# Turning normalised tiles by DMA instead of on TensorE, and a new order on ScalarE and GpSimd, in a hybrid decoder layer

### What is the reference?

```python
def layer(x, ...):
    h = rmsnorm(x, norm1_g)
    z = h @ w_in                      # 1024 -> 1536
    zx, zg, zp = z[..., :512], z[..., 512:1024], z[..., 1024:]
    xc, new_lru_buf = causal_dwconv(zx, lru_buf, lru_conv_w, lru_conv_b)      # 4 taps
    hl, h_last = rg_lru(xc, h0, ...)  # gates by 64x64 blocks, a = exp(..), sqrt(1 - a*a), linear scan
    lru_out = hl * gelu(zg)
    pool_out, new_pool_buf = pool_mixer(zp, pool_buf, pool_w, pool_scale, start)
    x = x + concatenate([lru_out, pool_out]) @ w_out
    h2 = rmsnorm(x, norm2_g)
    uc, new_ffn_buf = causal_dwconv(h2 @ ffn_up, ffn_buf, ffn_conv_w, ffn_conv_b)  # 3 taps, 6144 wide
    return x + (gelu(uc[..., :3072]) * uc[..., 3072:]) @ ffn_down, ...
```

### Which lines change?

Tiles 8 to 16 of the first norm are turned by a transposing DMA on SyncE's queue into H, with two new semaphores; TensorE's transposes, their banks and ScalarE's copies of these tiles go. Their order among SyncE's loads and spills is new. Exp and sqrt of segment 0 on ScalarE and its squares on GpSimd move from pass 0 into pass 1. On GpSimd the rstd of tiles 4 and 5 comes ahead of the pooling sums, the FFN state terms come behind the mixing products and squares of pass 4 instead of ahead of them, and the pooling state's copies come later. ScalarE no longer waits for the state terms, and VectorE waits for them later; in each pass VectorE does the gate products (f1) ahead of the tile norms. The load of the FFN state and the first up weights wait for the DMA turns.

```diff
+N1_PE = 8
+def h1_landed(j):
+    return tuple(16 * sum(i % 2 == r for i in range(N1_PE, j + 1)) for r in range(2))
...
+                def turn_n1(j):
+                    q.wait_ge(s["v_n1xn"], j + 1)
+                    e.dma_start_transpose(out=H[:, :, tile_col(j):tile_col(j) + 128], in_=xn1[j % 2]).then_inc(s["h1T%d" % (j % 2)], 16)
...
                 for k in range(NSEG + 1):
-                    if k + 2 < NSEG:
-                        for j in N1_OF[k + 2]:
-                            load_xa(j)
+                    n1 = N1_OF[k + 1] if 0 < k < NSEG - 1 else ()
+                    ahead = N1_OF[k + 2] if k + 2 < NSEG else ()
+                    o = O_OF[k - 1] if k > 0 else ()
+                    left = left_of(k)[1:] if 2 <= k < NSEG else ()
+                    for j in n1[:2]:
+                        turn_n1(j)
+                    for j in ahead[:2]:
+                        load_xa(j)
+                    for j in left:
+                        turn_n2(j)
+                        load_xb(j + 3)
+                    for j in n1[2:]:
+                        turn_n1(j)
+                    for j in ahead[2:]:
+                        load_xa(j)
                     if k == NSEG - 1:
                         q.wait_ge(s["v_n1xn"], NTILES)
-                        q.wait_ge(s["pe_n1"], NTILES)
+                        for r in range(2):
+                            q.wait_ge(s["h1T%d" % r], h1_landed(NTILES - 1)[r])
                         e.dma_start(out=hc.rearrange("p a b c -> p (a b c)"), in_=stffn_d[:, :]).then_inc(s["in_stffn"], 16)
-                    if k > 0:
-                        for j in O_OF[k - 1]:
-                            spill_x1(j)
-                            turn_n2(j)
-                            if j + 3 < NTILES:
-                                load_xb(j + 3)
+                    for j in o:
+                        spill_x1(j)
+                        if j == o[-1] and k < NSEG - 1:
+                            continue
+                        turn_n2(j)
+                        if j + 3 < NTILES:
+                            load_xb(j + 3)
...  GpSimd
+                    if k == 0:
+                        rstd1(n1[0])
+                        rstd1(n1[1])
+                        e.dma_start(out=w_out_bf, in_=w_out_v[:, :, :]).then_inc(s["in_wout"], 16)
+                        q.wait_ge(s["in_stpool"], 16)
+                        e.tensor_copy(out=zps[:, :, :, 0:15], in_=stpool).then_inc(s["p_set"], 1)
+                        e.tensor_copy(out=opool[:, :, 1:17, 0:7], in_=stpool[:, :, :, 8:15]).then_inc(s["p_set"], 1)
+                    if k == 1:
+                        squares(0)
                     half_sums(k)
...
-                        rstd1(n1[0])
-                        rstd1(n1[1])
-                        e.dma_start(out=w_out_bf, in_=w_out_v[:, :, :]).then_inc(s["in_wout"], 16)
-                    if k == NSEG - 1:
-                        state_terms()
                     for j in n1[2:]:
                         rstd1(j)
                     if k > 0:
                         for c in range(4):
                             mix(k - 1, c)
...
+                        squares(k)
+                    if k == NSEG - 1:
+                        state_terms()
                     for j in (o[:-1] if k < NSEG - 1 else o):
                         rstd2(j)
...  TensorE, passes 1 to 4
-                    for j in n1[:1]:
-                        n1_turn(j)
-                    for c in P_ORD[:2]:
+                    for c in P_ORD:
                         w_in_mm(k, 4 + c)
-                    for c in P_ORD[2:]:
-                        w_in_mm(k, 4 + c)
-                    for j in n1[1:2]:
-                        n1_turn(j)
                     for c in P_ORD:
                         pool_mm(k, c)
                     gates_mm(k)
-                    for j in n1[2:3]:
-                        n1_turn(j)
                     for i in range(8, 12):
                         w_in_mm(k, i)
                     w_out_mm(k - 1, o[0])
-                    for j in n1[3:]:
-                        n1_turn(j)
                     w_out_mm(k - 1, o[1])
                     w_out_mm(k - 1, o[2])
...  ScalarE
                         n1_out(n1[2])
                         n1_out(n1[3])
-                        decay(k)
+                        n1_sq(N1_OF[2][0])
+                        n1_sq(N1_OF[2][1])
                         for c in P_ORD:
                             pool_out(k, c)
-                        root(k)
-                    else:
...
+                        continue
+                    if k == 1:
+                        decay(0)
+                    for j in left[1:]:
+                        n2_sq(j)
+                    for c in P_ORD:
+                        zp_out(k, c)
+                    if k == 1:
+                        root(0)
...
-                q.wait_ge(s["p_hc"], 4)
                 up_id(0, 1, 0)
...  VectorE
                         recurrence(k - 1, (2, 3))
+                        f1(k)
                         for j in n1[2:]:
                             n1_xn(j)
-                        f1(k)
...
-                q.wait_ge(s["p_hc"], 4)
                 up_taps(0, 1)
                 up_taps(1, 1)
                 x1_add(o[0])
                 x1_add(o[1])
                 n2_xn(o[0])
+                q.wait_ge(s["p_hc"], 4)
                 up_first(0)
```

More of the change, by code:

```diff
@@ L253, in build_program @@
             continue
-        for j in n1[:1]:
-            number_n1(j)
-        number_zp(k, P_ORD[:2])
-        number_zp(k, P_ORD[2:])
-        for j in n1[1:2]:
-            number_n1(j)
+        number_zp(k, P_ORD)
         number_pool(k)
         number_gates(k)
-        for j in n1[2:3]:
-            number_n1(j)
         number_zg(k, range(4))
         number_wout(o[0])
-        for j in n1[3:]:
-            number_n1(j)
         number_wout(o[1])
@@ L563, in _ @@
                 e.tensor_copy(out=zxs[:, :, :, 0:3], in_=stlc).then_inc(s["p_set"], 1)
-                q.wait_ge(s["in_stpool"], 16)
-                e.tensor_copy(out=zps[:, :, :, 0:15], in_=stpool).then_inc(s["p_set"], 1)
-                e.tensor_copy(out=opool[:, :, 1:17, 0:7], in_=stpool[:, :, :, 8:15]).then_inc(s["p_set"], 1)
                 q.wait_ge(s["a_h1T"], S_TILE)
@@ L634, in gate_mult, with squares @@
                                     op=ALU.mult).then_inc(s["p_gm"], 1)
+                def squares(k):
+                    L = seg_len(k)
+                    for c in range(4):
+                        q.wait_ge(s["a_exp"], 4 * k + c + 1)
+                        if k > 0:
+                            q.wait_ge(s["p_mix"], 4 * (k - 1) + c + 1)
+                            q.wait_ge(s["v_oh"], 4 * (k - 1) + c + 1)
+                        q.wait_ge(s["p_tree"], 6 * (k + 1))
+                        e.tensor_tensor(out=a2[c][:, 0:L], in0=tr[c][:, 0:L], in1=tr[c][:, 0:L], op=ALU.mult).then_inc(s["p_a2"], 1)
                 for k in range(NSEG):
@@ L639, in _ @@
                     left = left_of(k)
-                    L = seg_len(k)
                     if k == NSEG - 1:
                         q.wait_ge(s["v_n1xn"], NTILES)
+                        for r in range(2):
+                            q.wait_ge(s["h1T%d" % r], h1_landed(NTILES - 1)[r])
                         load_up(0)
@@ L775, in w_in_mm @@
                     q.wait_ge(s["in_win%d" % (3 if i in (2, 3) else i // 4)], 16)
-                    q.wait_ge(s["a_h1T"], N1_OF[k][-1] + 1)
+                    last = N1_OF[k][-1]
+                    if last < N1_PE:
+                        q.wait_ge(s["a_h1T"], last + 1)
+                    else:
+                        for r in range(2):
+                            q.wait_ge(s["h1T%d" % r], h1_landed(last)[r])
                     if h:
@@ L946, in n1_sq @@
                     q.wait_ge(s["in_xa%d" % (j % 4)], 16 * (j // 4 + 1))
-                    if j >= 2:
+                    if j >= N1_PE + 2:
+                        q.wait_ge(s["h1T%d" % (j % 2)], h1_landed(j - 2)[j % 2])
+                    elif j >= 2:
                         q.wait_ge(s["pe_n1"], j - 1)
@@ L1070, in _ @@
                         n1_out(n1[3])
-                        decay(k)
+                        n1_sq(N1_OF[2][0])
+                        n1_sq(N1_OF[2][1])
                         for c in P_ORD:
                             pool_out(k, c)
-                        root(k)
-                    else:
[L1076 to L1102, removed]
+                        continue
[7 more added lines that the diff above has]
+                        root(0)
+                    for j in n1[2:]:
+                        n1_sq(j)
+                    for c in P_ORD:
+                        pool_out(k, c)
+                    gates(k)
+                    for c in range(4):
+                        gz_out(k, c)
+                    decay(k)
```

(5 more changed lines are left out.)

### Where does the old version spend its time?

How to read it: one execution, slowest core, us unless ns; L and a number is a source line. 1 busy time by engine, 2 the same in 40 slices (tenths; PEclk the granted TensorE clock), 3 DMA queues, 4 the chain that set the end, 5 groups by cost and what they waited for, 6 DMA issues and landing times.

```text
span 845.7 us, 11595 instructions; the slowest of 8 cores (837.4 to 845.7 us)
## 1 busy us (share of the span) xinstructions
PE 726.2 (86%) x3711; PEld 367.2 (43%) x3762; DVE 508.1 (60%) x760; ACT 380.5 (45%) x626; POOL 297.5 (35%) x316
## 2 busy tenths in 40 slices
PE   1756669497970996999999999999999999999996
PEld 1324234243440443555555555555555444444442
DVE  2452947939690585888888788888888314222222
ACT  3349546575750543555565555556555211111111
POOL 5063424535435342445345344434433401000000
PEclk9979879799995898999999999999999999999998
DMA  9997107324395452550453233124302945333321
GB/s 190 131 255 145 51 28 183 113 62 126 92 189 105 100 149 82 76 75 7 71 75 39 37 51 51 23 27 51 50 1 51 191 102 171 102 108 108 106 101 50
DMA packets 67709, 78.79 MB, mean 93 GB/s; under 512 B 22208, under 2 KB 52288, under 8 KB 67648
## 3 DMA queue, kind: packets, MB, share of 16 engines
q0 software_dynamic: 35728, 24.42, 21.9%
q1 hardware_dynamic: 31920, 53.63, 21.7%
HBM read 78.66 MB, written 19.32 MB: 116 GB/s over the span
## 4 chain that ended last, share of the span: by engine, by line
PE 66%; DMA 10%; issue 8%; DVE 7%; ACT 4%; POOL 4%; SPq 0%; POOLq 0%; DVEq 0%; ACTq 0%
PE ps L851 31%; PE ps L917 21%; PE ps L845 9%; DMA x1s<-sb_arena 3%; DMA sb_arena<-w_in 3%; ACT sb_arena L938 3%; PE ps L780 3%; PE ps L829 2%; DVE sb_arena L1232 2%; DMA sb_H<-sb_arena 1%; POOL sb_H L578 1%; DVE sb_arena L1163 1%; ACT L938 1%; DVE sb_arena L1152 1%; DMA sb_arena<-stffn 1%
## 5 line engine op out<-in xcount | busy, mean ns | idle before, releaser
L1313 DVE SCALAR_TENSOR_TENSOR sb_arena<-ps,sb_vecs,sb_arena 128x832 f32<-128x832 f32 (+4 forms) x384 | 284.6, 773 | 69.9 <-ACT sb_arena L938 59.9
L851 PE MATMUL ps<-sb_H,sb_xa 128*128 128x418 bf16 (+1 forms) x1536 | 276.9, 341 | 6.6 <-DMA sb_H<-sb_arena 6.6
L938 ACT ACTIVATE sb_arena<-ps,sb_vecs 128x832 f32<-128x832 f32 (+6 forms) x184 | 162.5, 892 | 176.5 <-PE ps L851 145.7
L851 PEld LDWEIGHTS ps<-sb_H,sb_xa 128*128 128x128 bf16 x1536 | 150.9, 98 | 130.7 <-issue 9.7
L633 POOL TENSOR_TENSOR sb_arena<-sb_arena 128x832 bf16<-128x832 f32 (+1 forms) x72 | 124.5, 1729 | 203.5 <-ACT sb_arena L938 173.6
L938 ACT ACTIVATE sb_arena<-sb_arena 128x832 f32<-128x832 f32 (+5 forms) x126 | 102.8, 831 | 181.0 <-DVE sb_arena L1368 157.2
L780 PE MATMUL ps<-sb_H,sb_arena 128*128 128x448 bf16 (+4 forms) x478 | 101.2, 373 | 9.4 <-DMA sb_arena<-w_in 3.0
L542 POOL TENSOR_SCALAR sb_stats<-sb_stats 128x1 f32<-128x1 f32 x51 | 15.0, 293 | 219.6 <-ACT sb_arena L938 218.7
L845 PE MATMUL ps<-sb_H,sb_xa 128*128 128x512 bf16 x362 | 82.0, 379 | 1.2
L917 PE MATMUL ps<-sb_arena 128*128 128x512 bf16 x331 | 78.1, 379 | 0.5
L917 PE MATMUL ps<-sb_H,sb_arena 128*128 128x512 bf16 x334 | 77.3, 379 | 0.3
(11 more groups left out here) (84 smaller groups left out, 577.3 us busy)
## 6 DMA issues: line engine op xcount, KB each, us to landing
sb_xa<-ffn_up POOLq DMA_DIRECT2D x24, 512.0 KB, 8.4
x1s<-sb_arena SPq DMA_DIRECT2D x17, 512.0 KB, 5.3
sb_arena<-x1s SPq DMA_DIRECT2D x17, 512.0 KB, 4.4
y<-sb_arena SPq DMA_DIRECT2D x17, 512.0 KB, 2.9
sb_xa<-xp SPq DMA_DIRECT2D x16, 512.0 KB, 7.3
sb_arena<-xp SPq DMA_DIRECT2D x16, 512.0 KB, 5.4
sb_arena<-ffn_down POOLq DMA_DIRECT2D x5, 512.0 KB, 12.1
sb_arena<-w_in POOLq DMA_DIRECT2D x2, 1024.0 KB, 27.7
```

The source lines that it names most:

```text
L851: ins = e.matmul(bk[:, SLOT_AT + n0 * i:SLOT_AT + n0 * i + UP_N[i]], lhsT=wt[:, kc, :], rhs=H[:, kc, c0 + n0 * i:c0 + n0 * i + UP_N[i]], s ...
L938: return e.activation(out=out, in_=in_, func=func, **kw)
L1313: e.scalar_tensor_tensor(out=o_, in0=i_, scalar=vcol(V_FCW, a * 48 + ch), in1=o_, op0=ALU.mult, op1=ALU.add).then_inc(s["v_ut"], 1)
```

### How long did it take before?

| | |
|---|---|
| median of 3 runs | 845.24 us (845.01 to 846.18) |
| the profiled execution, its own time | 847.26 us |
| its span on the slowest core (core 2) | 845.7 us |
| spans of the 8 cores | 837.4 to 845.7 us |
| granted TensorE clock, mean of each core | 0.948 to 0.954 |
| PE busy | 726.2 us (86%) |
| DVE / ACT / POOL busy | 508.1 / 380.5 / 297.5 us |
| PE in the chain that ended last | 66% of the span |
| a transposing DMA of one tile in that chain (at 130.51 us) | 4.80 us |
| passes k = 1, 2, 3, 4 begin on PE at | 70.7, 134.65, 185.46, 229.52 us |

### Faster or slower?

Faster: a run takes 3.7% less time than it did.

The changed kernel takes 814.33 us (median; 813.99 to 814.52) against 845.71 us for the kernel before: a ratio of 0.9628, 95% interval 0.9609 to 0.9646, faster by 31.4 us. In some executions of either kernel the cores of one die show a lower granted clock and take longer (859.85 us in a fourth execution of the changed kernel); they are left out, and where a run has no others, the cores at the usual clock are read. The profiled execution took 814.52 us; its slowest core is core 7, span 813.0 us. The mean granted clock of its cores is 0.958 to 0.965 (0.948 to 0.954 before).

A forecast was written before the change was run, and what follows sets the result against it. Bound: TensorE, saturated in the FFN, so the gain is its waits ahead of that. Terms 9 + 9 + 8 + 16 = 42 us, plus some 1 us for slow matmuls, gave 802 us, between 791 and 815.

The forecast's parts named there:

- The turns of tiles 10 and 13, 9 us each: Passes 1 and 2: transposing DMA ends TensorE's waits of 13.72 and 9.43 us, gate projections run during VectorE's scans; 9 us each.
- hid behind the output projections: SyncE's nine more transposes, 4.80 us each, cause no stop: each has about 10 us of output projections ahead of its reader.
- Another 8 us in pass 1: Pass 1: tile 8's wait goes, and exp and sqrt no longer precede the convolution's copies on ScalarE; scans start earlier, 8 us.
- The last pass, 16 of 22 us: Last pass: mixing ahead of the FFN state terms shortens the output projection's 22.71 us wait; 16 of 22 us gained.
- The stops that came back: Last pass: tile 11's rstd and VectorE's last scans behind the state terms; rest of 22 us returns before the last output projection.
- One more us from TensorE's slow matmuls after the long idle time: Last pass: some 1 us gained on TensorE's matmuls after the long idle time (1.49 us for three, 0.81 elsewhere).
- The other side: Transposes queue behind spills and loads, first projections wait, the FFN state lands later and holds the last scans: 850 us; slower 0.03.

### Why was the prediction right in the whole and off in three of its terms?

Forecast was 802 us in a range of 791 to 815; measured 814.33, 0.7 us inside the edge. That it lies inside is luck as much as judgement, as nearly all the errors go one way.

The largest cause of the 31.4 us is that the turns of the late tiles no longer stand in TensorE's in-order queue: with these turns put back on TensorE (and with them SyncE's order and VectorE's order of gate products and norms) the kernel took 829.9 us, 15.6 more. Second is the order on GpSimd in the last pass: with the FFN state terms alone back ahead of the mixing products it took 825.2 us, 10.9 more. Times of passes below are means over the eight cores of one profiled execution, where no core is named.

- The turns of tiles 10 and 13, 9 us each: right. TensorE had stood 13.7 and 9.4 us for VectorE's normalised tiles, with 8 us of gate projections behind that needed neither. Putting the turns back cost pass 1 8.1 us and pass 2 9.2. The transposing DMAs (4.5 us to landing, the median of all 26 of both norms) hid behind the output projections as said: TensorE waited for none of the first norm's.
- Another 8 us in pass 1, from the wait for tile 8's turn and from exp and sqrt of the first segment leaving ScalarE's pass 0, so that the scans start earlier: this step failed in its size and in its mechanism. Pass 1 shortened by 14.0 us, not 17, and pass 0 grew by 2.9. Tile 8's wait of 7 us did go, but not through the DMA: with the turns back on TensorE, and the new order in pass 0 kept, it was absent on all eight cores. Nor was it the move of exp and sqrt by itself: with exp, sqrt and squares put back alone, pass 1 stayed at 49.8 us (49.3 with them moved). I took an earlier start of the taps for earlier scans: the taps did begin 8.5 us earlier in the pass, and the lead went into waits for ScalarE's copies of the projections and into VectorE instructions that lasted two to three and a half times as long. The reordered rstd, which I gave no price, relieves ScalarE as well: on core 2 its gate activations of segment 0 began at 58.4 us, against 63.9 before and 61.0 with the rstd order alone put back. Only with both undone did pass 1 lengthen, to 54.4 us on cores 4 to 7.
- The rstd order in pass 0: missing from the sum, and it costs. GpSimd's pooling sums used to fill the time before tile 4's sum of squares; now they wait behind the rstd of tiles 4 and 5 and in turn hold those of tiles 6 and 7. With the old order alone the kernel took 810.8 us, 3.6 less, and pass 0 3.7 us less. On cores 4 to 7 the two pass 0 moves together are worth 0.4 us, where I had counted some 8 with tile 8's wait.
- The last pass, 16 of 22 us: mechanism right, size off. The part ahead of the output projection of segment 3 shortened by 18.5 us, not 22: TensorE's wait of 22.7 us fell to 1.8 on the slowest core, and its waits for the pooling sums ahead of it grew from 3.8 to 5.3. The stops that came back are of the size forecast: 3.8 and 5.2 us on the slowest core, 6.4 in the mean of the eight. The cause is the one forecast too, the rstd of tile 11 behind the state terms: with the terms behind all the mixing products the stops were gone and the kernel took 807.0 us. Net of the stops and of the slow matmuls of the next item the pass gave 13.5 us, where the forecast had 16 and 1.
- One more us from TensorE's slow matmuls after the long idle time: it came there, and went again elsewhere. Before, on core 2, the granted clock was 0.50 from 274 to 280 us, right behind the stop of 22.7 us: the lower of its two levels (1.2 of 2.4 GHz). From the start of that output projection to the next up projections TensorE took 12.4 us before and 10.9 in the changed kernel, 1.4 less. But behind the new stop of 3.4 to 5.6 us the last output projection took 8.4 us up to the next up projections instead of 6.8 (granted clock 0.53 from 264 to 266 us on core 7), 1.6 more, which is why the join to the FFN is 1.2 us longer. With the state terms behind all the mixing products it took 6.9. A new slow stretch stands in pass 1 as well: behind a stop of 4.6 us for the pooling sums the granted clock was 0.50 from 88 to 96 us on core 7, and two pooling matmuls took 0.90 us there and 0.54 elsewhere.
- The other side, transposes queued behind spills and a later FFN state: it did not come. The state's load was issued 27.1 us after the last pass began on core 7; before, on core 2, 27.2.

Forecast minus measured: 802.2 (845.2 less the sum of 43) against 814.3 leaves 12.1 us. By the passes 3.0 are pass 1, 2.9 pass 0, 3.5 the last pass, and 1.9 the longer join and FFN (1.2 + 0.7), less 0.7 that passes 2 and 3 gave beyond the forecast: 10.6. The other 1.5 lies between one profiled execution of each kernel and the medians.

### What carries over to other kernels?

On an engine that takes instructions in order, an instruction that waits also holds all that stands behind it and needs nothing of it, and both make its price: find the long waits first, then look at what is queued behind, and move the waiting piece to an engine whose queue has nothing urgent. Before you credit a wait that goes, follow what the moved piece now stands ahead of: the state terms, moved behind the mixing products, gave back 5 of 18.5 us through the rstd behind them, and the rstd order cost 3.6 us by pushing idle-time work onto the path. Two moves that relieve the same engine must be undone one at a time and together, as their values don't add. And a wait that is gone may have gone through another part of the change: undo the part that you credit and see whether the wait returns.

### What did the runs show of the hardware?

VectorE's instructions depended on what GpSimd did beside them. In pass 1 four casts of 128x448 took 4.42 us in the changed kernel and 1.29 us in the kernel with exp, sqrt and squares of segment 0 put back in pass 0. In the first GpSimd ran its squares and then its pooling sums beside them; in the second they had just ended. GpSimd's timeline of both, the changed kernel on core 7 first, then the other on core 2:

```profile
85.35 7.06 POOL L622 TENSOR_TENSOR sb_arena<-sb_arena 128x462 f32<-128x462 bf16 x6
```

```profile
80.18 6.38 POOL L622 TENSOR_TENSOR sb_arena<-sb_arena 128x462 f32<-128x462 bf16 x6 [1.27 <-ACT sb_arena L956]
```

The casts lie at 84.47 to 88.89 us beside the first, at 87.14 to 88.43 us behind the second (it ends at 86.56). The Trainium skill, "SBUF — State Buffer", section "SBUF: two separate sides", says that VectorE and GpSimd share one pair of ports as an exclusive lock, and that an operation which needs it waits for the other engine's whole instruction. The rows agree that one side waits: a cast went from 0.32 to 1.1 us beside GpSimd instructions of 1.2 us each (7.06 us for six). The loss can fall on the other side. In pass 3 of the changed kernel, core 7, the same casts kept their time, and the six pooling sums that ran beside them and the VectorE instruction behind them took 8.40 us instead of 6.38:

```profile
172.15 8.40 POOL L622 TENSOR_TENSOR sb_arena<-sb_arena 128x462 f32<-128x462 bf16 x6
```

```profile
176.59 1.29 DVE L1215 CAST sb_arena<-sb_arena 128x448 bf16<-128x448 f32 x4
```

The taps were not slowed: reading one operand from PSUM, they took 0.60 us each beside the squares (5.42 us for nine) as beside the pooling sums (7.19 us for twelve). No run moved the pooling sums alone, so the cause is argued from the overlap.
